# Square sums of q and k in two fp32r passes, with the remainder on VectorE and the rounding of the projection weights on ScalarE

**Trace summary.** The page is one execution under the profiler, slowest core; times in us unless marked ns, Lnnn a source line. Parts: engine busy times, 40 slices in busy tenths (PEclk is TensorE's granted clock), DMA queues, the critical chain, the costliest instruction groups (busy, mean ns, idle before and its releaser), DMA issues.

```text
span 2092.4 us, 29549 instructions
## 1 busy us (share of the span) xinstructions
PE 1981.1 (95%) x11256; PEld 1629.1 (78%) x11256; DVE 1291.3 (62%) x2447; ACT 865.7 (41%) x1392; POOL 136.8 (7%) x114
## 2 busy tenths in 40 slices
PE   5889999999999999969999899999999999999998
PEld 3667878888887878857776788787787888888877
DVE  7776778796869686749625755445455436633543
ACT  5644353544354443149402333535443438600321
POOL 0020202021111212000000000000000000000000
PEclk8999999999999999989999999999999999999999
DMA  7222323232323242548213131211313115211232
GB/s 286 83 76 70 96 80 107 66 101 71 105 68 102 71 121 67 170 146 289 89 43 139 44 103 32 89 72 61 101 32 111 70 73 210 90 51 42 88 112 81
DMA packets 130252, 204.47 MB, mean 98 GB/s; under 512 B 56853, under 2 KB 88341, under 8 KB 129089
## 3 DMA queue, kind: packets, MB, share of 16 engines
q1 hardware_dynamic: 130112, 202.58, 30.6%
HBM read 156.22 MB, written 42.11 MB: 95 GB/s over the span
## 4 chain that ended last, share of the span: by engine, by line
PE 43%; DVE 6%; ACT 3%; issue 2%; DMA 1%; SPq 0%; DVEq 0%; ACTq 0%
PE m_job L1708 5%; PE m_job L1710 5%; PE m_job L1709 5%; PE e_b L2421 4%; PE e_b L2422 4%; PE e_b L2423 4%; PE p_out L1352 2%; PE p_out L1353 2%; PE p_out L1354 2%; PE p_s L1991 1%; PE e_b L2492 1%; PE e_b L2491 1%; PE e_b L2490 1%; PE p_t L1980 1%; PE p_sc L1968 1%
## 5 line engine op out<-in xcount | busy, mean ns | idle before, releaser
L795 PE MATMUL p_job<-h_hi,w_hi 128*128 128x512 f32 x768 | 321.9, 419 | 16.7 <-DVE h_lo L185 15.2
L797 PE MATMUL p_job<-h_hi,w_lo 128*128 128x512 f32 x768 | 302.9, 394 | 0.0
L796 PE MATMUL p_job<-h_lo,w_hi 128*128 128x512 f32 x768 | 302.5, 394 | 0.0
L1708 PE MATMUL m_job<-h_hi,m_hi 128*128 128x512 f32 x576 | 244.4, 424 | 5.0 <-issue 4.2
L1710 PE MATMUL m_job<-h_hi,m_lo 128*128 128x512 f32 x576 | 227.3, 395 | 0.0
L1709 PE MATMUL m_job<-h_lo,m_hi 128*128 128x512 f32 x576 | 226.1, 392 | 0.0
L795 PEld LDWEIGHTS p_job<-h_hi,w_hi 128*128 128x128 f32 x768 | 146.1, 190 | 58.3 <-issue 16.2
L796 PEld LDWEIGHTS p_job<-h_lo,w_hi 128*128 128x128 f32 x768 | 146.2, 190 | 35.1 <-issue 7.6
L797 PEld LDWEIGHTS p_job<-h_hi,w_lo 128*128 128x128 f32 x768 | 146.0, 190 | 31.3
L633 ACT ACTIVATE pre<-p_job 128x512 f32<-128x512 f32 x96 | 56.8, 592 | 177.5 <-PE p_job L797 174.3
L1708 PEld LDWEIGHTS m_job<-h_hi,m_hi 128*128 128x128 f32 x576 | 109.1, 189 | 25.1 <-issue 5.4
(11 more groups left out here) (399 smaller groups left out, 4224.4 us busy)
## 6 DMA issues: line engine op xcount, KB each, us to landing
w_raw<-in_w SPq DMA_DIRECT2D x49, 512.0 KB
m_raw<-in_w SPq DMA_DIRECT2D x49, 512.0 KB, 3.6
rows<-grows SPq DMA_DIRECT2D x32, 512.0 KB, 6.7
ada<-in_ada_w SPq DMA_DIRECT2D x8, 1024.0 KB, 5.6
z_scr<-pre SPq DMA_DIRECT2D x16, 512.0 KB, 2.6
o_scr<-oT SPq DMA_DIRECT2D x64, 128.0 KB, 1.8
ob<-o_scr SPq DMA_DIRECT2D x16, 512.0 KB, 4.7
zb<-z_scr SPq DMA_DIRECT2D x16, 512.0 KB, 4.9
```

Of the source, the lines that this page charges most:

```text
L795: nc.tensor.matmul(bank, hi, h_hi[:, k, cut], start=(k == 0), stop=False)
L796: nc.tensor.matmul(bank, hi, h_lo[:, k, cut], start=False, stop=False)
L797: last = nc.tensor.matmul(bank, lo, h_hi[:, k, cut], start=False, stop=(k == KD - 1))
L1708: nc.tensor.matmul(bank, hi, h_hi[:, k, cut], start=(k == 0), stop=False)
```

**Old kernel.**

- time, median of 2 runs: 2097.02 us (2095.83 to 2098.21)
- profiled execution: time, span: 2094.25 us, 2092.4 us
- granted TensorE clock, mean: 0.983 of full speed
- TensorE matmul busy: 1981.1 us (95%)
- VectorE busy: 1291.3 us (62%)
- ScalarE busy: 865.7 us (41%)
- recurrent stage with its projection: about 76 to 895 us of the span
- there: busy TensorE, VectorE, ScalarE: 795.81, 623.04, 354.95 of 819 us

**Computes.**

```python
proj = h @ w_in
qkv, z, b_lin, a_lin = jnp.split(proj, [...], axis=-1)
qkv = jax.nn.silu(causal_depthwise_conv(qkv, conv_w)).astype(f32)
q, k, v = jnp.split(qkv, [GDN_QK_W, 2 * GDN_QK_W], axis=-1)
q = jnp.repeat(l2norm(q.reshape(bsz, t, GDN_QK_HEADS, dh)), rep, axis=2) * (dh ** -0.5)
k = jnp.repeat(l2norm(k.reshape(bsz, t, GDN_QK_HEADS, dh)), rep, axis=2)
...
def l2norm(x):
    return x * lax.rsqrt(jnp.sum(x * x, axis=-1, keepdims=True) + EPS)
```

**Modification.** The square sum of 512 tokens was one fp32 product of ones with the squares. Now ScalarE writes the squares twice, once in fp32 and once rounded to fp32r, VectorE subtracts the two (`nrest`, one slice after the squares in the list), and TensorE sums both parts in fp32r. The places of the sums and squares in the list move. The buffer of the two parts lies over that of the second v head, which brings two waits. ScalarE, and no longer VectorE, rounds the weights of all jobs from iteration 1 on; VectorE still takes their remainder. The table `cols` is cut from 64 to 48 columns.

```diff
-            for m, (square, total, scale) in enumerate(((1, 5, 6), (7, 11, 14), (17, 22, 23), (24, 28, 30))):
+            for m, (square, rest, total, scale) in enumerate(((1, 2, 7, 8), (8, 9, 14, 15), (16, 17, 22, 23), (23, 24, 28, 30))):
                 w = (m // 2, m % 2)
                 behind.append((square, ("nsquare",) + w))
+                behind.append((rest, ("nrest",) + w))
                 behind.append((total, ("nsum",) + w))
                 behind.append((scale, ("norm",) + w))
...
+        with ExitStack() as early:
+            early.enter_context(nc.sbuf_tensor("qv_first", [P, 2, T], F32))
+            sq_r = early.enter_context(nc.sbuf_tensor("nsq_r", [P, 2, HALF], F32R))
         qv = sb("qv", [P, 3, T])
...
-                        if s[0] == "evac":
+                        if s[0] == "split" and JOB_AT[1] <= job(i, s[1]) + 1 < N_JOBS:
+                            J = job(i, s[1]) + 1
+                            act.wait_ge(w_in, 16 * (J + 1))
+                            act.wait_ge(half_done, 2 * (J - 1))
+                            nc.scalar.activation(w_hi[:, J % 2, :], w_raw[:], ACT.Copy).then_inc(w_hi_done, 1)
+                        elif s[0] == "evac":
...
+                            if j == 3 or j < 0:
+                                act.wait_ge(nss_done, 4 * (late(i, j)[0] + 1))
...
+                            if i >= 1:
+                                act.wait_ge(v_ready, 4 * i)
                             nc.scalar.activation(nsq, src, ACT.Square).then_inc(nsq_done, 1)
+                            nc.scalar.activation(sq_r[:, 0, :], src, ACT.Square).then_inc(nhi_done, 1)
...
-                            pe.wait_ge(nsq_done, m + 1)
+                            pe.wait_ge(nlo_done, m + 1)
...
-                            nc.tensor.matmul(p_pre[:], ones[:], nsq, start=True, stop=True).then_inc(nss_done, 1)
+                            nc.tensor.matmul(p_pre[:], ones_r[:], sq_r[:, 0, :], start=True, stop=False)
+                            nc.tensor.matmul(p_pre[:], ones_r[:], sq_r[:, 1, :], start=False, stop=True
+                                             ).then_inc(nss_done, 1)
...
-                    nc.vector.tensor_copy(w_hi[:, J % 2, :], w_raw[:]).then_inc(w_hi_done, 1)
+                    if J < JOB_AT[1]:
+                        nc.vector.tensor_copy(w_hi[:, J % 2, :], w_raw[:]).then_inc(w_hi_done, 1)
                     dve.wait_ge(w_hi_done, J + 1)
...
+                        elif s[0] == "nrest":
+                            m = 4 * i + 2 * s[1] + s[2]
+                            dve.wait_ge(nsq_done, m + 1)
+                            dve.wait_ge(nhi_done, m + 1)
+                            nc.vector.tensor_tensor(sq_r[:, 1, :], nsq, sq_r[:, 0, :].bitcast(F32), ALU.subtract
+                                                    ).then_inc(nlo_done, 1)
```

More of the change, by code:

```diff
@@ L392, in stage_deltanet @@
         oT = sb("oT", [P, 2, 2, P])
-        cols = sb("cols", [P, NT, 64])
+        cols = sb("cols", [P, NT, 48])
         eg = sb("eg", [P, NT, V_HEADS])
@@ L400, in stage_deltanet @@
         gbias = sb("gbias", [P, KD])
+        ones_r = sb("b_ones_r", [P, P], F32R)
         cond = kT[:, 0, :]
@@ L424, in stage_deltanet @@
         pad_set = sem("b_pad"); silu_done = sem("b_silu")
-        nsq_done = sem("b_nsq"); nss_done = sem("b_nss"); nln = sem("b_nln"); nexp = sem("b_nexp"); nmul = sem("b_nmul")
+        nsq_done = sem("b_nsq"); nhi_done = sem("b_nhi"); nlo_done = sem("b_nlo"); ones_set = sem("b_ones"); nss_done = sem("b_nss"); nln = sem("b_nln"); nexp = sem("b_nexp"); nmul = sem("b_nmul")
         z_stored = [sem("b_zst0"), sem("b_zst1")]
@@ L682, in _ @@
                             act.wait_ge(g_pe, 1)
-                            nc.scalar.activation(cols[:].rearrange("p a b -> p (a b)"), p_turn[:], ACT.Copy
+                            nc.scalar.activation(cols[:], p_turn[:].rearrange("p (a b) -> p a b", a=NT)[:, :, 0:48], ACT.Copy
                                                  ).then_inc(g_act, 1)
@@ L821, in _ @@
                             m = 4 * i + 2 * s[1] + s[2]
-                            pe.wait_ge(nsq_done, m + 1)
+                            pe.wait_ge(nlo_done, m + 1)
                             if m >= 1:
                                 pe.wait_ge(nln, m)
+                            else:
+                                pe.wait_ge(ones_set, 1)
                             if i >= 1:
                                 pe.wait_ge(gram_used, 8 * i)
-                            nc.tensor.matmul(p_pre[:], ones[:], nsq, start=True, stop=True).then_inc(nss_done, 1)
+                            nc.tensor.matmul(p_pre[:], ones_r[:], sq_r[:, 0, :], start=True, stop=False)
+                            nc.tensor.matmul(p_pre[:], ones_r[:], sq_r[:, 1, :], start=False, stop=True
+                                             ).then_inc(nss_done, 1)
                         elif s[0] == "gram":
@@ L955, in _ @@
                 nc.vector.memset(adt[32:64, 2:3], 1.0).then_inc(pad_set, 1)
+                dve.wait_ge(keep["const_in"], 32)
+                nc.vector.tensor_copy(ones_r[:], ones[:]).then_inc(ones_set, 1)
                 split(2)
```

**Predicted.** TensorE was taken to bound the recurrent stage (busy 99.89 of 100 us). New waits for VectorE less the cheaper sums' gain made 5 to 6 us a head, 35 to 40 us in seven heads: 2131 us, range 2105 to 2152.

**After the run.** Run time went up by 4.7%.

The kernel after takes 2195.26 us (2194.92 to 2195.59), the kernel before 2097.02 us: a ratio of 1.047 (95% interval 1.0450 to 1.0491), 98 us slower. The profiled execution after has a span of 2193.8 us, 101.4 longer than before, and a mean granted clock of 0.963 where before had 0.983.

The account below looks back on a forecast made before the run.

Parts of the forecast that it names:

- Its own sum of 35 to 40 us: Total loss in the recurrent stage: 5 to 6 us a head net, in the seven heads with lane steps.
- A cheaper sum, 0.86 us becoming 0.46, saves 13 us: Square sums on TensorE: two fp32r matmuls replace one fp32 sum; the 32 sums save about 13 us.
- The first sum waits about 5 us for the remainder behind the first tap of k: First sum of q: its remainder queues on VectorE behind k's first convolution tap, so TensorE waits about 5 us.
- The second sum waits about 3 us more: Second sum of a head: its remainder stands behind a multiply and a 2.7 us lane step, about 3 us more.
- VectorE has caught up after that, and later sums do not wait: Later sums of a head: VectorE is level with the list after the second sum, so they should not wait.
- ScalarE's extra work fits into its idle time: ScalarE's extra squares, rounding and perhaps one table load a head fit into its idle time.
- perhaps one table load a head: On ScalarE, perhaps one added table load a head, fitting into its idle time.
- Nothing was put down for the clock: The prediction has no term for a slower TensorE clock after waits.
- 5 to 6 us a head net of everything: Loss per head: waits of about 5 and 3 us at the first two sums, less the gain.

**Why the prediction was wrong.**

The main cause of the 98 us is that the square sums (q and k in two halves each, four sums a head) now need a remainder from a VectorE that lags behind the work list. TensorE waited 75.6 us for it, at 22 of 32 sums, against 9.4 us at the sums before. With VectorE rounding the weights again and the new sums kept, the kernel still took 2172.3 us and TensorE waited 76.6 us; with the remainder moved to GpSimd the first sums of the heads, which had waited 40.9 us in all, did not wait (that kernel took 2173.0 us, as the third sums waited 43.7); with the remainder alone left out the kernel took 2143.7 us, so 52 of the 98 us come with it. TensorE then still waited 42.4 us at the sums, for ScalarE's squares: the rest came with two changes on ScalarE, its rounding of the weights and a new order of norm and SiLU. With all three undone the kernel took 2099.1 us, within 4 us of before.

The prediction said slower, 2131 us with a range of 2105 to 2152, and gave slower by over 2% a chance of 0.30. The direction and the first wait for VectorE's queue were right; the size was not, the time lies outside the range, and the later sums, ScalarE and the clock were misjudged. Its own sum of 35 to 40 us would give 2132 to 2137 us, a little above the 2131. Point by point:

- *A cheaper sum, 0.86 us becoming 0.46, saves 13 us.* Right where no wait precedes it: 0.47 us. A sum that follows a long wait costs more: in the head whose first sum came at 288.00 us after a wait of 5.67, the first matmul behind its two passes started at 289.02, 1.02 us later.
- *The first sum waits about 5 us for the remainder behind the first tap of k.* Right: 40.9 us in eight heads, 5.1 each, and 5.67 in the head that the estimate was read from, with the remainder directly behind that tap.
- *The second sum waits about 3 us more.* Too large: 6.6 us in all, 0.8 a head.
- *VectorE has caught up after that, and later sums do not wait.* Wrong: the fourth sums waited 24.1 us and the third 4.0. The remainder of the fourth stands behind three taps of v and a norm multiply in VectorE's list. VectorE is not all of it: with the remainder left out, the fourth sums still waited 13.1 us for ScalarE's squares. The first head, which has no lane steps and was counted as free, waited 2.53, 1.49 and 8.20 us at three of its sums. The sum was made for one lag and seven heads; there are four sums a head and eight heads.
- *ScalarE's extra work fits into its idle time.* Wrong, and 18 us by itself: the kernel before with only the weights' rounding moved to ScalarE took 2114.6 us. ScalarE's share of busy time was low, but its list is tied to TensorE's evacuations and to the norms, and VectorE, which takes the remainder of the weights in order, waited 78.8 us for it. The "perhaps one table load a head" was two: with the remainder on GpSimd they and the norm between the SiLU and the squares of k took 3.9 us ahead of the third sum. With the norm put back ahead of the SiLU alone, and VectorE's remainder left ahead of the sums, the kernel took 2198.4 us, no less than with the whole change; a likely reason, which no run isolates, is that TensorE had then already waited at the first sum. The Trainium skill, "ScalarE: Activation LUTs", section "What ACT_TABLE_LOAD costs", gives about 1283 ns for a load; this case's trace agrees, 1.28 us for each.
- *Nothing was put down for the clock.* This is about half of the 64 us that the forecast missed. After 5.67 us without work TensorE's matmuls stood 0.43 us apart instead of 0.23 until about 291.6, at the lower of its two levels, 1.2 and not 2.4 GHz; the granted clock of 282 to 288 us is 0.73 and of 288 to 294 us 0.70, where before had 1.00 in both stretches. The Trainium skill, "TensorE: Matmul & The Clock Gate", section "What's actually happening", says that the clock is held low unless activity releases it; the trace agrees, as the fall follows the wait. By the stage's idle and busy times this cost an estimated 39 us; by TensorE's busy time at the lower level (78.3 us, before 15.4) about 31.

The step that failed is so the term "5 to 6 us a head net of everything". It stands for the waits at all sums less the gain, and measured by the two spans the loss is 101 us over eight heads, 12.7 a head. What it left out are the waits at the third and fourth sums (28.1 us), the work put on ScalarE and the slow matmuls after a wait. The runs divide the loss by its causes: leaving the remainder out gave back 52 us, and undoing rounding and order on top of that 45. The split into waiting (66 us more at the sums) and slow clock (an estimated 31 to 39 us) is read from one trace each and rests on no separate run.

**What to carry to other kernels.**

When a matmul's operand is moved to another engine, don't ask whether that engine has idle time, but where its in-order queue stands when TensorE gets to the matmul; the distance between the two in time is the wait, for every such matmul and not just for the first. Count a long wait of TensorE twice: once as idle time, and once more for the slower matmuls that can follow it (here an estimated 31 to 39 us beside 66 us of waits). And when steps are moved to the same place of a list, look at which of them comes first there: a norm that slipped behind a SiLU brought two table loads and 3.9 us onto a chain. What that costs in time depends on whether something else is waited for already: put back alone, it gained nothing here.

**What was unexpected in the hardware.**

With the remainder moved to GpSimd, its subtraction of two tensors slowed VectorE's work on two tensors beside it: two taps of the convolution took 3.60 us instead of the 2.60 of the kernel before, and the subtraction itself 2.04 us instead of the 1.27 of another. The Trainium skill, "SBUF — State Buffer", section "Who interferes with whom", says that a VectorE instruction with two inputs in SBUF contends with a GpSimd instruction that reads SBUF; both are of that kind here, and the trace agrees.

Ln and then Exp each had a table load of 1.28 us ahead of them when they stood behind a SiLU without the load written by hand that the first norm of a pair has. The Trainium skill, "ScalarE: Activation LUTs", section "Table sets: the hidden batching unit", counts one load for Ln and then Exp, since one set holds both; here the measured count is two.
